# An expert stage turned round: tokens stationary, experts packed by column groups

## The chip, the cores and the metric

One core of one Trainium2 chip runs the whole program. The metric is the device time of one execution in microseconds, as the median of several runs.

## The reference, cut to what matters

Two transformer blocks run one after the other on 512 tokens of width 1024, all in float32. The change acts in the mixture of experts that ends the first block: each token picks one of four groups and two of that group's eight experts, so 1024 token slots are spread unevenly over 32 experts. How many slots an expert gets is known only at run time.

```python
def hierarchical_moe(h, w_group, b_group, w_router, b_router, w_gate, w_up, w_down):
    ...
    combine = jnp.sum(jax.nn.one_hot(expert_ids, N_EXPERTS, dtype=jnp.float32)
                      * w_top[..., None], axis=1)
    out = jnp.zeros(t.shape, jnp.float32)
    for e in range(N_EXPERTS):
        hid = jax.nn.silu(t @ w_gate[e]) * (t @ w_up[e])      # 1024 -> 256
        out = out + combine[:, e:e + 1] * (hid @ w_down[e]).astype(jnp.float32)   # 256 -> 1024
...
x = x + gate2[:, None, :] * ffn
```

Behind it the second block begins with a large feed-forward layer, here called ffn1.

## The kernel before

The slots are sorted by expert, and a one-hot matmul gathers their activations, transposed, into `m_xT` (1024 features by 1024 slots). Expert by expert, a window of 128 slots (CAP = P = 128) is the moving operand, and 128x128 blocks of the weights are the stationary one: 32 fp32 matmuls for gate and up, 16 for down, each recorded twice in the trace. The results go to `m_yT`; an expert with more than 128 slots is finished beforehand as an extra item. Weights arrive through a ring of two experts. When all experts are done, `m_yT` is transposed, split into high and low halves, and summed back to tokens through the transposed one-hot matrix `m_GT`, with the gate applied to the sums. TensorE's own order, gate-up of one expert and down of the one before, sets the order of the work.

Of the kernel before, what the change touches and what calls it, by code (L numbers as in the profile page):

```python
# [38 lines left out]
DILATIONS = (1, 4, 16)  # L39

# [9 lines left out]
def constants():  # L50
# [39 lines left out]
    parts["phase16"] = np.where((p // q) == (c // q), 0.0, -BIG)  # L90
    at, where = 0, {}
# [18 lines left out]
def build(nc, a, const_dram, out):  # L110

    ctx = ExitStack()
    with ctx:
        memory = ctx.enter_context(ExitStack())

        def sb(name, shape, dt=F32):
# [41 lines left out]
            "out_stored": ("ada_loaded6", 16), "tables_loaded": ("ada_loaded7", 16), "g_exps": ("ada1_ps", 6), "ada_half": ("ada1_taken", 5),  # L158
# [57 lines left out]
        for name, shape in tensors[:-1] + [("low_end", [P, 8192]), ("expert_out", [P, 8192]), ("small_end", [P, 2616]),  # L216
                                           ("places", [P, 4096]), ("h2_low", [P, 4096])]:
            view = ctx.enter_context(nc.sbuf_tensor(name + "_moe", shape, F32R))
            split.setdefault(name, view)
# [1617 lines left out]
        def act_norm2(act, scale, shift):  # L1837
# [8 lines left out]
            for t in (NT - 2, NT - 1):  # L1846
# [14 lines left out]
        m_xT = region(8192, KD * (SLOTS_ + CAP), "p (k s) -> p k s", k=KD)  # L1861
        m_yT = region(19000, KD * (SLOTS_ + CAP), "p (k s) -> p k s", k=KD)
        m_GT = region(0, 4096, "p (s t) -> p s t", base=split["low_end"], t=T)
        m_sg = region(28216, 4 * CAP, "p (b f) -> p b f", b=2)
        m_hid = region(28728, 4 * CAP, "p (b f s) -> p b f s", b=2, f=2)
        y_high = region(0, 8192, "p (s n) -> p s n", base=split["expert_out"], n=D)
        y_low = ([region(4096 + 512 * s, 512, base=split["low_end"]) for s in range(4)]
                 + [region(512 * s, 512, base=split["small_end"]) for s in range(4)],
                 [split["ring"][:, 4 + s // 4, 512 * (s % 4):512 * (s % 4) + 512] for s in range(8)])
# [3 lines left out]
        def mr(at, width, pattern=None, **kw):  # L1873
            r = region(17440 + at, width)
            return r.rearrange(pattern, **kw) if pattern else r
# [26 lines left out]
        r_wh, r_wl = (region(17440 - 16384 + 1392 + 8 * i, 8, "p (c t) -> p c t", base=split["small_end"], c=2) for i in range(2))  # L1902
        w_row = mr(0, SLOTS_ + CAP)
        r_offi = mr(1448, 32).bitcast(I32)
        o_expert = mr(1480, 16).bitcast(I32)
        o_place = mr(1496, 16).bitcast(I32)
        o_count = mr(1512, 2).bitcast(I32)

        gate2 = region(7168, D)
        diag2 = region(WHERE["cumsum"][0], D, base=K)  # L1910

        def act_router_weights(act):
            for n0, name in ((0, "w_group"), (N_GRP, "w_router")):
                act.dma_start(m_rw[:, :, n0:n0 + a[name].shape[-1]],
                              a[name][0].rearrange("(k p) n -> p k n", p=P)).then_inc(S("rw_loaded"), 16)

        def pe_route(pe):
# [10 lines left out]
            mm = pe.matmul(bank[2][:, P:2 * P], ones, r_M.rearrange("p t e -> p (t e)"), start=True, stop=True)  # L1928
            mm.then_inc(S("r_ranks"), 1)
            nxt(pe, "h2_ready", NT - 1)  # L1930
            pe.drain().then_inc(S("o_free"), 1)
# [6 lines left out]
            for t in range(NT):  # L1938
                nxt(pe, "r_G")
                for n in range(8):  # L1940
                    gather(n, h2_high, t, t == 0, False)
# [22 lines left out]
            for n in range(8):  # L1964
                s = (2 + n) % 8
                if n == 6:
                    nxt(pe, "w_row")
                for t in range(NT):
                    mm = pe.transpose(bank[s][:, t * P:(t + 1) * P], m_G[:, t, s * P:(s + 1) * P].bitcast(F32), ident)
                mm.then_inc(S("r_C_turned"), 1)  # L1970
            nxt(pe, "r_CT_even", 4)
            nxt(pe, "r_CT_odd", 4)
# [7 lines left out]
        def act_h2(act, t):  # L1980
            nxt(act, "h2_turned")
            for half in range(2):
                c = slice(512 * half, 512 * half + 512)
                act.activation(h2tok[:, t, c], bank[2 * t + half][:, :], ACT.Copy)
                act.activation(h2_high[:, t, c], bank[2 * t + half][:, :], ACT.Copy)
            act.drain().then_inc(S("h2_ready"), 1)

        def act_route(act):
# [12 lines left out]
            nxt(act, "m_x_ps")  # L2001
            for n in range(0, 8, 2):
                s = (2 + n) % 8
                nxt(act, "r_C_turned", 2 if n else 1)
                act.activation(m_GT[:, s, :], bank[s][:, :], ACT.Copy).then_inc(S("r_CT_even"), 1)
# [13 lines left out]
        def dve_route(dve):  # L2019
# [49 lines left out]
            dve.tensor_reduce(r_cnt, bank[2][:, P:2 * P].rearrange("p (t e) -> p e t", t=NT), AX_X, ALU.add)  # L2069
            dve.drain()  # L2070
            dve.tensor_tensor_scan(r_ends, r_cnt, r_cnt, 0.0, ALU.add, ALU.bypass)
            dve.drain()
            dve.tensor_tensor(r_off, r_ends, r_cnt, ALU.subtract)
            dve.drain()
            dve.tensor_copy(r_offi, r_off)
# [7 lines left out]
            dve.drain()  # L2083
            nxt(dve, "iota_wide")
            for t in range(NT):
                dve.tensor_scalar(m_G1[:, t, :], iota_wide, r_place[:, 0, t:t + 1], None, ALU.is_equal)
# [14 lines left out]
            dve_more_list(dve)  # L2101
# [3 lines left out]
            dve.memset(w_row[:, SLOTS_:SLOTS_ + CAP], 0.0)  # L2105
            nxt(dve, "w_row_ps", 2)
            for half in range(2):
                i = dve.tensor_copy(w_row[:, 512 * half:512 * half + 512], bank[half][:, :])
            i.then_inc(S("w_row"), 1)
            for n in range(1, 8, 2):  # L2110
                s = (2 + n) % 8
                nxt(dve, "r_C_turned", 2)
                dve.tensor_copy(m_GT[:, s, :], bank[s][:, :]).then_inc(S("r_CT_odd"), 1)
# [13 lines left out]
        gu = [ring[:, 2 * b:2 * b + 2, :].rearrange("p u (k n) -> p u k n", n=F_EXP) for b in range(2)]  # L2127
        dn = [ring[:, 4 + b, :].rearrange("p (f n) -> p f n", n=D) for b in range(2)]

        def flat_rows(w, e, n):  # L2130

            rows_ = w.shape[1]
            return w.rearrange("e k n -> (e k) n")[bass.ds(e * rows_, rows_), :].rearrange("(k p) n -> p k n", p=P)

        def sp_gate_up(sp, e, b):

            if not (isinstance(e, int) and e < 2):
                sp.wait_ge(S("gu_used"), e - 1)
            sp.dma_start(gu[b][:, 0], flat_rows(w_gate, e, F_EXP)).then_inc(S(f"gu_loaded{b}"), 16)
            sp.dma_start(gu[b][:, 1], flat_rows(w_up, e, F_EXP)).then_inc(S(f"gu_loaded{b}"), 16)  # L2140

        def sp_down(sp, e, b):
            if not (isinstance(e, int) and e < 2):
                sp.wait_ge(S("dn_used"), e - 1)
            sp.dma_start(dn[b], flat_rows(w_down, e, D)).then_inc(S(f"dn_loaded{b}"), 16)

        def sp_moe_first(sp):
            sp.wait_ge(S("slots_used"), MOE_AT)
            for e in range(2):
                sp_gate_up(sp, e, e)  # L2150
                sp_down(sp, e, e)

        def sp_moe(sp):

            sp_gate_up(sp, 2, 0)
            with sp.Fori(1, N_EXP // 2 - 1) as i:
                sp_gate_up(sp, 2 * i + 1, 1)
                sp_down(sp, 2 * i, 0)
                sp_gate_up(sp, 2 * i + 2, 0)
                sp_down(sp, 2 * i + 1, 1)  # L2160
            sp_gate_up(sp, N_EXP - 1, 1)
            sp_down(sp, N_EXP - 2, 0)
            sp_down(sp, N_EXP - 1, 1)

        def first_place(e, expert):
            return e.value_load(r_offi[0:1, bass.ds(expert, 1)], min_val=0, max_val=SLOTS_)

        def places(x, at):
            return x[:, :, bass.ds(at, CAP)]

        def weights_at(at):
            return w_row[:, bass.ds(at, CAP)].unsqueeze(1).broadcast_to([P, 2, CAP])

        def pe_gate_up(pe, dst, w, at):

            for u in range(2):
                for f in range(2):
                    c = (2 * u + f) * CAP
                    for k in range(KD):
                        mm = pe.matmul(dst[:, c:c + CAP], w[:, u, k, f * P:(f + 1) * P], m_xT[:, k, bass.ds(at, CAP)],  # L2180
                                       start=(k == 0), stop=(k == KD - 1))
            return mm

        def pe_down_t(pe, dst, w, hid):

            for k in range(KD):
                for f in range(2):
                    mm = pe.matmul(dst[k // 4][:, (k % 4) * CAP:(k % 4 + 1) * CAP], w[:, f, k * P:(k + 1) * P],  # L2188
                                   hid[:, f, :], start=(f == 0), stop=(f == 1))
            return mm  # L2190

        def chunks(b):
            return b[:, 0:4 * CAP].rearrange("p (k s) -> p k s", s=CAP)

        def pe_moe(pe):
            def gate_up(i, b):
                at = first_place(pe, 2 * i + b)
# [256 lines left out]

# [1230 lines left out]
```

## Time and profile before

| what | us |
|---|---|
| median of three runs (2352.95 to 2392.19) | 2354.67 |
| the profiled execution's own time | 2354.67 |
| its span | 2352.8 |
| TensorE busy in the span | 2265.8 (96%) |
| extra item (one expert with over 128 slots) on TensorE | 594.27 to 609.67 |
| 32 experts on TensorE | 609.67 to 954.5 |
| transposes and sums back to tokens, up to ffn1 | 954.5 to 1005.17 |
| first sum of the second output half begins | 979.86 |
| SiLU of one expert on ScalarE, 128x256 | 0.384 |
| multiply by the up half on VectorE, 128x256 | 0.422 |
| a 128x512 copy from PSUM on VectorE | 0.692 |

The span is one profiled execution; the times of events count from its start. A TensorE busy share near 100% says that it had work without a break, not that the array was full. Every fp32 matmul shows as two records; an fp32r matmul as one.

### The profile page before, as it was taken

Reading aid. Unit: us, or ns where it says so; the run is one execution under the profiler, and the core shown is the slowest. Engines: PE = TensorE matmul, PEld = TensorE weight load, DVE = VectorE, ACT = ScalarE, POOL = GpSimd, SP = SyncE. Lnnn points to the kernel's source line nnn. Section 1 sums busy time; section 2 is a strip of 40 time slices with the busy share of each in tenths; the row PEclk is TensorE's granted clock in tenths of the full one; section 3 lists DMA queues with packets and bytes.
Section 4 is the critical chain, followed back from the end, with each engine's and each line's share of the span. In section 5 each row is a group of like instructions: output and inputs, shape, how many; then the busy total and the mean of one; then the engine's idle time right before and its main releaser. Section 6 shows DMA issues by size and latency. Waiting matters only on the chain.

```text
span 2352.8 us, 31496 instructions
## 1 busy us (share of the span) xinstructions
PE 2265.8 (96%) x12699; PEld 1887.4 (80%) x12700; DVE 830.6 (35%) x1308; ACT 689.8 (29%) x1048; POOL 653.9 (28%) x265
## 2 busy tenths in 40 slices
PE   7999899998999999999999999999999999999998
PEld 3886788876899999878888878888856877888887
DVE  5386444445111111522231061433716424232302
ACT  4355333432110101332221142432434324222212
POOL 0413234220000000044434434334404433334432
PEclk9999899998999999999999999999999999999999
DMA  9218100022588887222332322223413232322222
GB/s 313 74 52 264 59 1 1 1 71 76 170 287 301 286 300 271 72 72 89 97 100 90 108 91 90 72 84 115 126 54 107 90 108 72 105 91 89 91 105 82
DMA packets 220361, 278.04 MB, mean 118 GB/s; under 512 B 9703, under 2 KB 199107, under 8 KB 220260
## 3 DMA queue, kind: packets, MB, share of 16 engines
q1 hardware_dynamic: 213936, 267.69, 34.7%
q10 hardware_dynamic: 4948, 4.67, 0.7%
q0 software_dynamic: 1376, 4.26, 0.6%
q8 instruction: 72, 1.18, 0.2%
q14 instruction: 29, 0.24, 0.0%
HBM read 272.36 MB, written 4.24 MB: 118 GB/s over the span
## 4 chain that ended last, share of the span: by engine, by line
PE 88%; DVE 4%; ACT 2%; issue 1%; SPq 1%; DMA 1%; DVEq 1%; ACTq 1%; POOL 0%; POOLq 0%
PE bank L2565 54%; PE bank L2180 10%; PE bank L2188 5%; PE bank L1625 2%; PE bank L1618 1%; PE bank L3370 1%; PE bank L3389 1%; PE bank L475 1%; SPq L347 1%; PE bank L2393 1%; PE bank L2394 1%; PE bank L993 1%; PE bank L3013 1%; PE bank L1935 1%; PE bank L1576 1%
## 5 line engine op out<-in xcount | busy, mean ns | idle before, releaser
L2565 PE MATMUL bank<-hT_high_split,ring_split 128*128 128x512 f32 x2496 | 795.9, 398 | 4.7 <-DVEq L2688 3.0
L2565 PEld LDWEIGHTS bank<-hT_high_split,ring_split 128*128 128x128 f32 x2496 | 469.2, 188 | 117.9 <-DVEq L2688 3.5
L2565 PE MATMUL bank<-hT_split,ring_split 128*128 128x512 f32 x1248 | 491.1, 394 | 0.0
L2549 POOL TENSOR_TENSOR ring_split<-ring,ring_split 128x2048 fp32r<-128x2048 f32 x64 | 296.3, 4632 | 437.0 <-ACT ring_split L2520 437.0
L2520 ACT ACTIVATE ring_split<-ring 128x2048 fp32r<-128x2048 f32 x108 | 207.0, 1916 | 632.8 <-DMA ring<-in_ffn_w_up 189.6
L2565 PEld LDWEIGHTS bank<-hT_split,ring_split 128*128 128x128 f32 x1248 | 234.7, 188 | 56.7 <-issue 0.2
L2926 POOL TENSOR_TENSOR ring_split<-ring,ring_split 128x2048 fp32r<-128x2048 f32 x40 | 185.5, 4638 | 324.9 <-ACT ring_split L2520 324.9
L2565 PE MATMUL bank<-ring_split,hid_high_split 128*128 128x512 f32 x848 | 270.2, 399 | 3.5 <-DVE hid_low_split L1473 2.5
L2180 PE MATMUL bank<-arena,ring 128*128 x2048 | 235.4, 276 | 0.8 <-issue 0.8
L2180 PEld LDWEIGHTS bank<-arena,ring 128*128 128x128 f32 x2048 | 232.7, 193 | 1.0 <-issue 1.0
L2565 PE MATMUL bank<-ring_split,hid_low_split 128*128 128x512 f32 x576 | 214.5, 397 | 0.8 <-issue 0.8
L2565 PEld LDWEIGHTS bank<-ring_split,hid_high_split 128*128 128x128 f32 x848 | 160.1, 189 | 43.4 <-DVE hid_low_split L1473 2.7
L2525 POOL TENSOR_TENSOR ring_split<-ring,ring_split 128x512 fp32r<-128x512 f32 x12 | 15.8, 1326 | 504.3 <-ACT ring_split L2520 452.2
L2693 DVE TENSOR_TENSOR arena<-arena,bank 128x512 f32<-128x512 f32 x44 | 30.3, 688 | 345.3 <-ACT arena L2670 342.0
L2565 PEld LDWEIGHTS bank<-ring_split,hid_low_split 128*128 128x128 f32 x576 | 108.6, 189 | 27.1 <-issue 1.2
L2188 PE MATMUL bank<-arena,ring 128*128 128x128 f32 x1024 | 119.4, 275 | 0.0
L2188 PEld LDWEIGHTS bank<-arena,ring 128*128 128x128 f32 x1024 | 116.8, 192 | 0.0
L2252 DVE TENSOR_TENSOR arena<-arena,bank 128x256 f32<-128x256 f32 x32 | 13.5, 422 | 220.9 <-ACT arena L2230 220.9
L2696 DVE CAST hid_high_split<-arena 128x512 f32 (+1 forms) x44 | 81.0, 1840 | 6.9 <-issue 6.4
L1684 POOL TENSOR_TENSOR arena<-arena,constants 128x512 f32<-128x512 f32 x40 | 51.5, 1301 | 113.2 <-PE bank L1618 74.9
L2565 PE MATMUL bank<-hid_low_split,ring_split 128*128 128x512 f32 x224 | 78.1, 394 | 0.0
L2230 ACT ACTIVATE arena<-bank 128x256 f32<-128x256 f32 x32 | 12.3, 384 | 216.9 <-PE bank L2180 216.9
(496 smaller groups left out, 2763.7 us busy)
## 6 DMA issues: line engine op xcount, KB each, us to landing
ring<-in_w_in SPq DMA_DIRECT2D x45, 1024.0 KB, 5.2
ring<-in_w_gate SPq DMA_DIRECT2D x32, 1024.0 KB, 5.5
ring<-in_w_up SPq DMA_DIRECT2D x32, 1024.0 KB, 8.1
ring<-in_w_down SPq DMA_DIRECT2D x32, 1024.0 KB, 7.5
ring<-in_ffn_w_gate SPq DMA_DIRECT2D x22, 1024.0 KB, 5.3
ring<-in_ffn_w_up SPq DMA_DIRECT2D x22, 1024.0 KB, 5.3
ring<-in_ffn_w_down SPq DMA_DIRECT2D x22, 1024.0 KB, 4.9
ring<-in_w_ada SPq DMA_DIRECT2D x16, 1024.0 KB, 6.7
```

The costliest lines, as they stand in the source:

```text
L347: sp.dma_start(ada_w[:, i], w_ada[:, 256 * i:256 * i + 256].rearrange("(k p) n -> p k n", p=P))\
L475: mm = pe.matmul(bank[7][g, 0:256], cact[:, k:k + 1].broadcast_to([P, 32]), w[:, k, :], start=(k < 4), stop=(k >= 4))
L1625: mm = pe.matmul(bank_b(u)[:, j * P:(j + 1) * P], Xs[u % 2][:, j, :], TT[u % 4][:, j, :], start=True, stop=True)
L1684: pool.tensor_tensor(MTl[u % 3], MT[u % 2], four(con(f"level{LEVELS[n]}")), ALU.mult)\
L2180: mm = pe.matmul(dst[:, c:c + CAP], w[:, u, k, f * P:(f + 1) * P], m_xT[:, k, bass.ds(at, CAP)], start=(k == 0), stop=(k == KD - 1))
L2188: mm = pe.matmul(dst[k // 4][:, (k % 4) * CAP:(k % 4 + 1) * CAP], w[:, f, k * P:(k + 1) * P], hid[:, f, :], start=(f == 0), stop=(f == 1))
L2520: act.activation(high(n), raw(n), ACT.Copy).then_inc(S(f"{tag}_high"), 1)
L2549: pool.tensor_tensor(low(n), raw(n), high(n).bitcast(F32), ALU.subtract).then_inc(S(f"{tag}_low"), 1)
L2565: mm = pe.matmul(dst, left[l], right[r], start=start and n == 0, stop=stop and n == 2)
L2693: dve.tensor_tensor(hid, f_sg[:, u % 2, :], bank[2 * (u % 3) + 1][:, :], ALU.mult)
L2696: dve.tensor_copy(at[0], hid)
L2926: pool.tensor_tensor(low(n), raw(n), high(n).bitcast(F32), ALU.subtract).then_inc(S("mix_low"), 1)
```

## The change

Token windows become the stationary operand and the weights, 512 columns at a time, the moving one. The experts are sorted by slot count. The eight largest form groups of one expert (128 array columns), the next eight groups of two (64 columns each), the last sixteen groups of four (32 columns each): 16 groups. What exceeds these widths becomes extra items, run ahead as before. The hidden rows are transposed on TensorE and weighted; the down products are multiplied by the gate, split into high and low, and summed to the tokens in the group's own pass, behind the next group's down products, and VectorE adds them to the residual. The transposes and sums at the end and `m_GT` go. The weight ring has four experts; gate and up are laid out so that a partition reads eight consecutive rows of an expert. Loads start when the sorted list is there, and all but the first three experts after the extra items.

```diff
+EXTRA = ([(0, P), (0, 2 * P), (0, 3 * P), (1, P), (1, 2 * P), (1, 3 * P), (2, P), (2, 2 * P)]
+         + [(rank, P) for rank in range(3, 7)] + [(rank, P // 2) for rank in range(8, 15)]
+         + [(rank, P // 4) for rank in range(16, 31)])
+GROUPS = [ranks for j in range(4) for ranks in ((2 * j,), (8 + 2 * j, 9 + 2 * j), (2 * j + 1,),
+                                                tuple(range(16 + 4 * j, 20 + 4 * j)))]
+LOADS = [rank for ranks in GROUPS for rank in ranks]
...
+        def load_gate_up(sp, dst, e, done):
+            for u, w in enumerate((w_gate, w_up)):
+                sp.dma_start(dst[:, u], expert_rows(w, e).rearrange("(p k) n -> p k n", p=P)).then_inc(S(done), 16)
...
+            def gate_up(x):
+                if x >= 4:
+                    sp.wait_ge(S("e_gu"), GROUP_OF[x - 4] + 1 + before("e_gu"))
+                experts[x] = sp.value_load(e_expert[0:1, LOADS[x]:LOADS[x] + 1], min_val=0, max_val=N_EXP - 1)
+                load_gate_up(sp, gu[x % 4], experts[x], f"gu_loaded{x % 4}")
...
+            nxt(sp, "items_done")
+            for i in range(2, N_GROUP):
+                xs = range(FIRST_OF[i], FIRST_OF[i] + len(GROUPS[i]))
+                for x in xs:
+                    gate_up(x)
+                for x in xs:
+                    down(x)
...
+        def pe_hidden(pe, dst, w, window, tiles):
+
+            m = P // tiles
+            for k in range(KD):
+                for g in range(tiles):
+                    c = slice(m * g, m * g + m)
+                    mm = pe.matmul(dst[c, :].rearrange("p (u n) -> p u n", u=2), window[:, k, c], w[g][:, :, k, :],
+                                   start=(k == 0), stop=(k == KD - 1))
...
+        def pe_hid_turn(pe, dst):
+            for f in range(2):
+                mm = pe.transpose(dst[:, f * P:(f + 1) * P], m_hid[:, f * P:(f + 1) * P], ident)
...
+        def pe_down(pe, dst, w, tiles, half):
+            m = P // tiles
+            for f in range(2):
+                for g in range(tiles):
+                    c = slice(m * g, m * g + m)
+                    mm = pe.matmul(dst[c, :], m_hidT[:, f, c], w[g][:, f, 512 * half:512 * half + 512],
+                                   start=(f == 0), stop=(f == 1))
...
+        def pe_to_tokens(pe, dst, t, half):
+            left, c = slot_token[:, t * P:(t + 1) * P], slice(512 * half, 512 * half + 512)
+            pe.matmul(dst, left, y_high[:, c], start=True, stop=False)
+            return pe.matmul(dst, left, y_low[:, c], start=False, stop=True)
...
+                pe_hidden(pe, bank[0], [gu[b] for b in rings], xw[i % 2], tiles).then_inc(S("e_gu"), 1)
+                pe.wait_ge(S("e_hid"), i + 1 + before("e_hid"))
+                pe_hid_turn(pe, bank[1]).then_inc(S("e_turned"), 1)
...
+                for half in range(2):
+                    if i:
+                        pe.wait_ge(S("e_scaled"), 2 * i - 1 + half + before("e_scaled"))
+                    pe_down(pe, bank[2 + half], [dn[b] for b in rings], tiles, half).then_inc(S("e_y_ps"), 1)
+                if i:
+                    pe.wait_ge(S("e_slots"), i + before("e_slots"))
+                    pe.wait_ge(S("e_y_low"), 2 * i + before("e_y_low"))
+                    for t in range(NT):
+                        to_tokens(i - 1, t)
...
+            column = {ranks: (ranks[0], 8 + (ranks[0] - 8) // 2, 12 + (ranks[0] - 16) // 4)[len(ranks) // 2] for ranks in GROUPS}
+            for i, ranks in enumerate(GROUPS):
+                dve.wait_ge(S("e_sg"), i + 1 + before("e_sg"))
+                if i:
+                    dve.wait_ge(S("e_turned"), i + before("e_turned"))
+                dve_hid(dve).then_inc(S("e_hid"), 1)
+                dve.wait_ge(S("e_turned"), i + 1 + before("e_turned"))
+                if i:
+                    dve.wait_ge(S("e_y_ps"), 2 * i + before("e_y_ps"))
+                dve_hidT(dve, xw[i % 2]).then_inc(S("e_hidT"), 1)
+                if i:
+                    for t in range(NT):
+                        added(i - 1, t)
+                dve_slot_token(dve, e_q[:, column[ranks]:column[ranks] + 1]).then_inc(S("e_slots"), 1)
+                for half in range(2):
+                    dve.wait_ge(S("e_y_ps"), 2 * i + half + 1 + before("e_y_ps"))
+                    dve_scale(dve, half).then_inc(S("e_scaled"), 1)
...
-            pe_moe_end(pe)
```

## Rows read from the trace of the kernel before

**Rows 1.** Chain of waits that ended last, in time order: start us, length us, what.
```profile
580.60 7.39 PE bank L1958 x32
...
609.67 16.09 PE bank L2180 x128
...
929.49 7.15 PE bank L2180 x64
936.63 3.57 PE bank L2188 x32
...
1005.17 54.84 PE bank L2565 x234
```

**Rows 2.** TensorE groups kept apart by shape; the columns of section 5.
```profile
L475 PE MATMUL bank<-ring,cact 128*32 128x256 f32 x256 | 18.0, 400 | 0.0
```

**Rows 3.** Busy time by stretch: the first loads, and 120 us of experts.
```profile
0.00:58.00 58.00, 44.48 (x179) 22.81 (x181) 29.60 (x57) 23.20 (x37) 0.19 (x4) 0.91 0.99 317
...
640.00:760.00 120.00, 120.00 (x1077) 120.00 (x1076) 17.63 (x34) 11.42 (x23) 0.00 (x0) 1.00 0.88 295
```

## What I expect, before the result

> Between 609.67 us and 954.5 us TensorE alone sets the time: 32 experts at 7.15 + 3.57 = 10.72 us each, without a gap [rows 1]. The loads keep up at 295 GB/s, 0.88 of the queues' time, so full queues would give about 335 GB/s [rows 3].
>
> The change streams 512 weight columns past resident tokens. One fp32 record of 128 columns now takes 111.7 ns (7.15 us / 64), so 512 columns take 0.447 us, and a group of one expert costs 16 and 8 such records: again 10.72 us. The gain is that groups of two and four experts share the array by columns. The only such pattern before is line 475: four column tiles, 256 columns, 18.0 us / 256 = 70 ns a record against 223 ns alone, 3.2 times as fast [rows 2]. A four-expert group then costs 13.4 us. Sixteen groups: 8 x 10.72 + 4 x 12.2 + 4 x 13.4 = 188 us. Added to each group: 16 token-sum matmuls at 0.231 us (7.39 us / 32) and some waiting for the adds, 4.2 us; turn and SiLU chain, exposed, about 2.5 us; 107 us in all. That makes 295 us, and the loads (91 MB after three prefetched experts, 272 us) just fit below it.
>
> The extra item stays, since one expert exceeds 128 slots, and takes some 7 us longer; the groups start near 617 us. The old combine of 50 us between experts and ffn1 (which starts at 1005.17 us) shrinks to the last group's scaling, split and adds, about 8 us, and the same 21 us from the first token sum to ffn1. So ffn1 starts at about 930 us, 75 us earlier; nothing behind it changes.
>
> The strongest way to be slower: column tiles do not overlap with 512-column streams, and 32 x 10.72 = 343 us replaces 188: 155 us more, 2435 us. Further extra items, from ranks over 64 or 32 slots, would cost near 30 us each, loaded and computed in series.
>
> I predict 2280 us, between 2240 and 2345. Faster by over 2%: 0.81; within 2%: 0.09; slower by over 2%: 0.10.

## The result and the profile after

The new kernel takes 2293.52 us (median of 12 runs, 2280.38 to 2327.0) against 2355.05 us (12 runs) before; the ratio is 0.9708, 95% interval 0.9679 to 0.9737. On 2355 us that is 69 us less (62 to 76), a time of about 2286 us. Some runs of either kernel are slower at a lower granted clock, and the ratio is that of the fast runs alone.

The profiled execution took 2315.26 us, span 2313.5 us: some 28 us of it were lost ahead of the change, where the granted clock between 200 and 300 us was 0.60 instead of 0.93, so times of the changed stage are counted here from the residual add that both kernels make just before it (517.52 us before, 545.12 us after).

The chain of waits of the new kernel, in time order (start us, length us, what), answers to [rows 1]. L2301 is gate and up, L2315 the down products.

```profile
545.12 1.24 DVE residual L1818
...
612.52 7.40 PE bank L2006 x32
...
626.24 10.57 DMA arena<-in_w_down
636.85 9.15 PE bank L2301 x16
...
663.66 8.82 PE bank L2301 x16
...
777.00 13.28 DMA arena<-in_w_down
790.63 5.34 PE bank L2315 x32
799.93 6.88 PE bank L2301 x16
...
808.73 3.67 PE bank L2315 x8
816.16 7.04 PE bank L2301 x32
825.28 3.65 PE bank L2315 x16
...
846.12 13.21 DMA arena<-in_w_down
859.68 5.15 PE bank L2315 x32
...
928.75 3.64 PE bank L2315 x32
...
966.51 13.56 PE bank L2674 x57
```

The two chains give this table. The start of the groups is the first group's gate and up; their end is the end of the last down products.

| stretch | before, us | after, us | change |
|---|---|---|---|
| residual add to the extra item | 76.8 | 91.7 | +15.0 |
| extra item to the first group | 15.4 | 26.8 | +11.4 |
| 32 experts | 344.8 | 268.7 | -76.1 |
| experts to ffn1 | 50.7 | 34.1 | -16.5 |
| sum | 487.7 | 421.4 | -66.3 |

The sum agrees with the 69 us of the timed runs. The groups won 76 us and the end 16.5; the two stretches ahead gave 26 back.

Busy time by stretch of the new kernel answers to [rows 3] (the last three numbers are granted clock, share of the queues' time, GB/s). The third line is one whole cycle of eight experts, the last two are gate and up of a single group and of a group of four.

```profile
640.00:760.00 120.00, 101.43 (x381) 45.30 (x380) 45.11 (x78) 11.41 (x20) 23.54 (x24) 0.95 0.64 256
760.00:880.00 120.00, 106.09 (x460) 49.11 (x460) 56.47 (x98) 11.29 (x21) 26.31 (x29) 0.97 0.89 358
777.00:846.10 69.10, 61.28 (x265) 28.21 (x264) 32.24 (x57) 6.45 (x12) 14.96 (x16) 0.98 0.91 365
...
799.93:806.80 6.87, 6.87 (x17) 2.69 (x15) 3.96 (x7) 1.23 (x2) 2.69 (x3) 1.00 1.02 423
779.95:787.00 7.05, 7.05 (x65) 1.97 (x64) 4.02 (x7) 1.23 (x2) 2.81 (x3) 1.00 1.03 415
```

Four experts' gate and up, 64 records, take 7.05 us; one expert's 16 records take 6.87 us. So four column tiles share the array 3.9 times over: 110 ns a record against 429 ns. The Trainium skill's page "TensorEngine Tiling (Array Packing)", under "Theoretical Speedup", gives up to 4x when the small dimension is at most 32; this trace agrees, with 3.9.

TensorE's waits in the 16 groups (line, waited for, us in total, times, longest us) show what is left between the matmuls:

```profile
PE bank L2307 <- DVE arena L2408: 15.0, 16, 1.0
PE bank L2315 <- DMA arena<-in_w_down: 8.1, 4, 2.2
PE bank L2315 <- issue: 3.9, 7, 0.6
PE bank L2315 <- DVE arena L2411: 3.5, 5, 0.7
```

The SiLU chain before the turn costs 1 us a group. The loads stop TensorE before the down products of the four groups of four, by 2.0 us on average and at most 2.2. Three of these four down products then took 5.34, 5.34 and 5.15 us where the fourth took 3.64. Busy times of the second and the fourth of them:

```profile
790.63:796.00 5.37, 5.37 (x33) 1.63 (x33) 0.00 (x0) 0.00 (x0) 0.00 (x0) 0.68 0.71 299
928.75:932.40 3.65, 3.65 (x33) 1.17 (x33) 0.00 (x0) 0.00 (x0) 0.00 (x0) 1.00 0.02 4
```

TensorE had no gap in either; the granted clock was 0.68 in the one and 1.00 in the other, and 5.34 us times 0.68 is 3.63. So the three cost 4.9 us more through the clock, beside the 8.1 us of waits.

### The profile page after: what moved, and what is told of

It is laid out like the page before. It is cut to its first block, busy times and chain, and to the rows that moved or that the text cites. A ratio compares the mean times of both kernels' runs of the same rounds, so it can differ in the third digit from the quotient of the medians.

```text
span 2313.5 us, 26264 instructions
## 1 busy us (share of the span) xinstructions
PE 2174.6 (94%) x10439; PEld 1649.1 (71%) x10439; DVE 909.4 (39%) x1432; ACT 672.9 (29%) x1013; POOL 718.3 (31%) x333
## 4 chain that ended last, share of the span: by engine, by line
PE 84%; DVE 5%; DMA 4%; ACT 2%; issue 2%; SPq 1%; POOL 1%; DVEq 1%; ACTq 0%; POOLq 0%; PEld 0%; PEldq 0%
PE bank L2674 56%; PE bank L2301 4%; PE bank L2315 3%; DMA arena<-in_w_down 3%; PE bank L1643 2%; PE bank L1636 1%; PE bank L3479 1%; PE bank L3498 1%; PE bank L493 1%; PE bank L1011 1%; PE bank L1981 1%; PE bank L2321 1%; PE bank L2322 1%; SPq L365 1%; PE bank L989 1%
## 5 line engine op out<-in xcount | busy, mean ns | idle before, releaser
L2388 POOL TENSOR_TENSOR places_moe<-arena,places_moe 128x512 fp32r<-128x512 f32 x34 | 42.6, 1273 | 244.2 <-ACT places_moe L2377 218.7
L2427 DVE TENSOR_TENSOR residual<-residual,bank 128x512 f32<-128x512 f32 x136 | 83.5, 682 | 84.8 <-PE bank L2322 84.7
L2301 PE MATMUL bank<-ring,arena 128*32 128x512 f32 (+2 forms) x256 | 86.4, 601 | 2.6 <-POOL arena L2383 2.1
L2927 DVE TENSOR_SCALAR arena<-arena 128x1024 f32<-128x1024 f32 x2 | 5.1, 2528 | 191.1 <-DMA constants<-in_mix_norm_pre 97.2
L2377 ACT ACTIVATE places_moe<-arena 128x512 fp32r<-128x512 f32 x32 | 19.7, 630 | 204.3 <-DVE arena L2423 204.3
L2301 PE MATMUL bank<-arena 128*128 128x512 f32 (+1 forms) x144 | 65.5, 609 | 13.4 <-DMA arena<-in_w_down 13.4
L2321 PE MATMUL bank<-places_moe 128*128 128x512 f32 x136 | 60.9, 448 | 9.7 <-POOL places_moe L2388 9.7
```

What stands on the lines that cost most here:

```text
L2301: mm = pe.matmul(dst[c, :].rearrange("p (u n) -> p u n", u=2), window[:, k, c], w[g][:, :, k, :], start=(k == 0), stop=(k == KD - 1))
L2321: pe.matmul(dst, left, y_high[:, c], start=True, stop=False)
L2388: return pool.tensor_tensor(y_low[:, c], y_scaled[:, c], y_high[:, c].bitcast(F32), ALU.subtract)
L2427: return dve.tensor_tensor(X[:, t, c], X[:, t, c], src[:, :], ALU.add)
```

## The experiments

### The whole array for each expert of a group

```diff
-                    mm = pe.matmul(dst[c, :].rearrange("p (u n) -> p u n", u=2), window[:, k, c], w[g][:, :, k, :],
-                                   start=(k == 0), stop=(k == KD - 1))
+                    mm = pe.matmul(dst[:, :].rearrange("p (u n) -> p u n", u=2), window[:, k, :], w[g][:, :, k, :],
+                                   start=(k == 0 and g == 0), stop=(k == KD - 1 and g == tiles - 1))
...
-                    mm = pe.matmul(dst[c, :], m_hidT[:, f, c], w[g][:, f, 512 * half:512 * half + 512],
-                                   start=(f == 0), stop=(f == 1))
+                    mm = pe.matmul(dst[:, :], m_hidT[:, f, :], w[g][:, f, 512 * half:512 * half + 512],
+                                   start=(f == 0 and g == 0), stop=(f == 1 and g == tiles - 1))
```

> This run gives every expert of a group of two or four the whole 128 columns of the array instead of its own 64 or 32; the products of a group's experts then fall on top of each other, so that part of the computation is changed. Number and length of the matmuls, loads and waits stay. If the gain comes from column packing, four quads and four pairs no longer share the array: 4 x 3 + 4 x 1 = 16 passes of 6.88 + 3.65 = 10.5 us more, 168 us, less some 15 us of waits for loads that they hide: near 2440 us (2420 to 2460), well above the kernel before. If the gain came from the longer rows of the loads and the shorter combine, and the array was not what the packing filled, it stays under 2310 us.

Measured: 2434.14 us (two runs), ratio to the kernel before 1.0347 (1.0317 to 1.0377). Its chain of waits:

```profile
632.75 8.81 PE bank L2301 x16
643.53 3.67 PE bank L2315 x8
647.20 13.75 PE bank L2301 x32
663.02 7.11 PE bank L2315 x16
...
690.12 27.48 PE bank L2301 x64
719.67 13.97 PE bank L2315 x32
...
1040.57 13.97 PE bank L2315 x32
```

The records and their order are the same; only the tiles are gone. A pair's gate and up take 13.75 us instead of 7.04, a quad's 27.48 instead of 7.05, and the groups together 421.8 us (632.75 to 1054.54) instead of 268.7. Without packing the turned-round stage is 77 us longer than the old one. The packing is the whole gain of the stage, and more.

### The old short rows of gate and up

```diff
-                sp.dma_start(dst[:, u], expert_rows(w, e).rearrange("(p k) n -> p k n", p=P)).then_inc(S(done), 16)
+                sp.dma_start(dst[:, u], expert_rows(w, e).rearrange("(k p) n -> p k n", p=P)).then_inc(S(done), 16)
```

The order of the features in the gathered tokens goes back with it.

> This run is the new kernel with the old layout of gate and up: a partition reads eight rows of 1 KB instead of one run of 8 KB. If the loads only just fit below TensorE (65 of 69 us in a cycle of eight experts), then two thirds of a cycle's 25.2 MB at about 317 GB/s, as in the first 58 us, instead of about 418 take 12 us more, some 10 us a cycle and 40 us in all: about 2325 us. If TensorE and its chain of waits set the cycle and the loads have slack, at most 8 us more: 2286 to 2294 us.

Measured: ratio 0.9776 (0.9748 to 0.9804), 0.0068 above the new kernel's 0.9708, which is 16 us. That lies between the two expectations. In its trace the groups took 281.4 us (671.31 to 952.74) instead of 268.7. One line of its busy times, 80 us of groups, then TensorE's waits in the groups:

```profile
850.00:930.00 80.00, 67.73 (x281) 31.34 (x280) 33.11 (x58) 6.94 (x14) 18.56 (x22) 0.98 1.04 350
```

```profile
PE bank L2300 <- DMA arena<-in_w_up: 13.0, 3, 4.5
...
PE bank L2314 <- DMA arena<-in_w_down: 2.9, 1, 2.9
```

The queues are now full (share 1.04, against 0.91 in a cycle with long rows), and TensorE waits for the last loads of the groups of four, 15.9 us in all and up to 4.5 us at a time. But full queues moved 350 GB/s even with short rows, more than the 317 of [rows 3] on which 40 us were reckoned. The loads do bound the cycle in this form; the long rows are worth about 16 us.

### The long rows alone, in the kernel before

```diff
-            return w.rearrange("e k n -> (e k) n")[bass.ds(e * rows_, rows_), :].rearrange("(k p) n -> p k n", p=P)
+            return w.rearrange("e k n -> (e k) n")[bass.ds(e * rows_, rows_), :].rearrange("(p k) n -> p k n" if n == F_EXP else "(k p) n -> p k n", p=P)
```

The features of the gathered tokens are put in the same order as in the new kernel.

> This run is the kernel before with the new layout of gate and up alone. Its TensorE has no gap in 345 us of experts, so faster loads should give nothing: 2355 us, within 5 us. If the layout gave the new kernel its gain by itself, the time falls by 30 us or more, to 2325 us or less.

Measured: ratio 1.0029 (0.9998 to 1.0059). Its busy times in the stretch of [rows 3]:

```profile
640.00:760.00 120.00, 120.00 (x1077) 120.00 (x1076) 17.63 (x34) 11.40 (x23) 0.00 (x0) 1.00 0.75 296
```

The queues' share falls from 0.88 to 0.75 at the same 296 GB/s, and TensorE's 120 us stay full. The layout does what it should and gives nothing while TensorE sets the pace.

### The extra item's load released after the gathers

```diff
                 mm.then_inc(S("m_x_ps"), 1)
+            pe.drain().then_inc(S("o_free"), 1)
             nxt(pe, "w_split")
...
             nxt(pe, "gate_taken")
-            pe.drain().then_inc(S("o_free"), 1)
```

The signal moves to a place right behind the gathers; in the kernel before it stood ahead of them.

> This run is the new kernel with one signal moved: the load of the extra item may start when the gathers are done, and no longer after the weights of the slots, the token places and the gate are through. If the late load is what puts the start of the groups off beyond the prediction, the 10.6 us that TensorE waits for it go, and the time falls by about 10 us, to 2276 us. If routing or the loads of the first groups set that start, it moves by under 3 us.

Measured: ratio 0.9684 (0.9633 to 0.9735), about 6 us below the new kernel, with intervals that overlap. The trace is clearer:

```profile
530.14 1.24 DVE residual L1818
...
602.21 4.90 DMA arena<-in_w_down
607.11 1.17 issue
608.28 8.81 PE bank L2302 x16
...
634.75 8.81 PE bank L2302 x16
```

The extra item starts 78.1 us after the residual add (91.7 in the new kernel) and the first group 104.6 us after it (118.5). The new kernel's profile had a lower clock in routing (0.83 between 500 and 600 us, against 0.86 in the run without tiles); the run without tiles has 116.5 us (632.75 - 516.26), so the signal is worth about 12 us of start in the profiles. TensorE's idle time ahead of the item fell from 13.4 to 2.7 us: the item's down weights still land last, at 607.11 us. In the timed runs the difference is not separated from zero.

## Why the prediction was right in the whole, and which of its terms were off

The main cause is stated first: 24 of the 32 experts now share the array by columns. With the same number of matmuls, each on the whole array (the products of a group's experts then fall on top of each other), the kernel took 2434.1 us, 148 us above the new kernel's 2286 (0.9708 of 2355), and the groups took 421.8 us instead of 268.7. The old stage took 344.8. The prediction was 2280 us.

- TensorE alone sets the old stage: right. With the loads' share of the queues cut from 0.88 to 0.75 by longer rows, the old kernel's time stayed (ratio 1.0029).
- A group of one expert costs 10.72 us, as an expert did: right. It took 6.88 + 3.67 = 10.55 us.
- Column tiles speed a group of four up by 3.2 times, read from an early stage with 256-column streams: mis-sized. Here it was 3.9 times; a quad's gate and up took 7.05 us and a pair's 7.04 us, so gate and up of a whole group cost what those of one expert cost. The early stage ran in 16 bursts of 16 records, of which the first took 1.94 us and the others 1.07, so its mean held a slow burst and many short ones; what the length of the streams itself does, no run separates. For the pair (12.2 us reckoned, 7.04 + 3.65 = 10.69 measured) no row was given. That and a shorter exposed chain (about 2 us a group of one or two instead of 2.5) brought the groups in at 268.7 us, where 295 with the last token sums had been reckoned.
- The loads just fit below TensorE: right in kind, by other numbers. In stretches of 7 us they flow at 415 to 423 GB/s, not at 335, but their share of the queues over a cycle is only 0.91, because an expert's slot is not freed until its group has been read: SyncE, which issues the loads, waited for gate and up matmuls 15 times between 600 and 933 us, 143.6 us in all. TensorE waited 8.1 us for down weights in all. With the old 1 KB rows the queues were full at 350 GB/s and the kernel about 16 us slower (ratio 0.9776).
- The groups start near 617 us: wrong by 19 us. Taken back by the 27.6 us that the profiled run lost earlier, they started at 636 us. The prediction let the extra item begin when it did before and run 7 us longer. It began 15.0 us later and ran 11.4 us longer. The step that failed is the start of its load: the new kernel gives the signal for it only after routing, token places and gate, so the chain holds 10.6 us of waiting for three loads that the old kernel had landed in time. With that signal given after the gathers, TensorE's idle time ahead of the item fell from 13.4 to 2.7 us, and the item and the groups started about 12 us sooner in the profile; the timed gain, about 6 us, is not clear of noise. No run shows what makes up the rest of the 19 us.
- The end shrinks from 50 to 29 us: nearly right, 34.1 us. The last group's adds, scaling and split lie open there.
- The sum to ffn1 slips: a start at 617 us, 295 us of groups and an end of 8 + 21 us make 941 us, not 930 (about 937 if the last group's token sums count once). The terms as they stand put ffn1 64 us earlier, not 75, and give about 2291 us instead of 2280.

That the time fell near the forecast is in part luck, as the misses cancelled: a start 19 us late and an end 5 us longer against groups 26 us shorter than reckoned. In the profile ffn1 began 66 us earlier.

The other side that was named, tiles that do not overlap, was priced at 2435 us. The run that takes the tiles away measured 2434.1 us. That closeness is luck too: its groups took 421.8 us where the terms of that price, 343 and 107 us, make 450, and they began at 632.75 us instead of 617.

## What to carry to other kernels

Matmuls that leave array columns empty can be turned round, so that the short side is stationary and several of them share the array; here four streams of 512 columns took the time of one. Before such a change, look at what stands next in line: loads that were hidden at 0.88 of the queues became nearly the bound, and longer rows, worth nothing before, became worth 16 us. When a helper stage ahead is rewritten too, check which signal lets its loads go: one late signal cost 12 us of start in the profile, though the timed runs do not separate that from zero.

## What had not been expected of the hardware

The first matmuls after the wait for the item's loads ran slowly. Busy times of the new kernel around the extra item:

```profile
624.00:636.80 12.80, 0.00 (x0) 0.00 (x0) 0.91 (x3) 1.28 (x1) 1.15 (x1) 0.63 0.95 362
636.85:641.00 4.15, 4.15 (x5) 1.85 (x6) 0.00 (x0) 0.00 (x0) 0.00 (x0) 0.51 0.05 19
641.00:646.00 5.00, 4.99 (x12) 1.90 (x10) 0.00 (x0) 0.00 (x0) 0.00 (x0) 1.00 0.00 0
```

TensorE had no matmul from 624 to 636.8 us; the next 4.15 us ran at a granted clock of 0.51, that is at 1.2 GHz, and after that at 2.4 GHz. The Trainium skill's page "TensorE: Matmul & The Clock Gate", in its part on the clock gate, describes this half rate after idle time; the trace agrees with 0.51. The item's gate and up took 9.15 us instead of 6.88, and the first group's 8.82 us: 4.2 us in all. With the item's load released after the gathers, both took 8.81 us, so most of this does not hang on the late load. Down products of the groups of four also ran at a lower clock behind their waits for the loads, at 0.68 in the second of these groups, though not behind every wait: in the fourth the clock stayed at 1.00.

Long rows raised the ceiling of the loads. With gate and up in runs of 8 KB a partition the queues, when full, moved 415 and 423 GB/s in single stretches of 7 us; with 1 KB rows they moved 350 over 80 us of full queues. The Trainium skill's page "DMA: Bandwidth & Descriptors", under "Where 436 GB/s comes from", puts the fabric's ceiling at 435.2 GB/s and says that for transfers between HBM and SBUF a limit of about 358 GB/s a core binds. The loads of this trace, with one core running, ran above that second limit, and their 423 GB/s lie just below the first.
